# Two transformer blocks in float32: weight slabs rounded six ahead, last squares summed on TensorE, decay levels handed over one by one, and three slabs in step at five stage heads

### What is the reference?

```python
# block 1
h = rmsnorm(x, g_pre[0]) * (1 + sc1) + sh1
x = x + 0.5 * gt1 * rmsnorm(swiglu(h, w_gu1, w_dn1), g_post[0])      # stage 0, "ffn"
h = rmsnorm(x, g_pre[1]) * (1 + sc2) + sh2
x = x + gt2 * rmsnorm(token_mixer(h, ...), g_post[1])                # stage 1, "mix1"
h = rmsnorm(x, g_pre[2]) * (1 + sc3) + sh3
x = x + 0.5 * gt3 * rmsnorm(swiglu(h, w_gu2, w_dn2), g_post[2])      # stage 2, "ffn"
# block 2
u = modulate(rmsnorm(h, norm1), sh1, sc1);  h = h + 0.5 * gt1 * swiglu(u, ffn1_w_in, ffn1_w_out)   # stage 3, "ffn"
u = modulate(rmsnorm(h, norm2), sh2, sc2);  h = h + gt2 * (mixed @ w_out)                          # stage 4, "mix2"
u = modulate(rmsnorm(h, norm3), sh3, sc3);  h = h + 0.5 * gt3 * swiglu(u, ffn2_w_in, ffn2_w_out)   # stage 5, "ffn"
return rmsnorm(h, final_norm)

# token_mixer: gated linear attention of 4 heads (q, k, v, decay), then forgetting attention of 16 heads
log_a = log_sigmoid(a_low @ w_a2 + b_a) / 16
S_t = diag(exp(log_a_t)) S_{t-1} + k_t v_t^T ;  o_t = q_t S_t        # per head, causal
```

### What was edited?

- The two spare slabs of the next stage are fetched, rounded and differenced before the last six slabs of an ffn stage (before the last two of a mixer stage), ahead of those slabs, instead of after them. `order` gives the new sequence for the counts that the engines wait on.
- GpSimd adds five of the eight squared tiles of a half (the running sum is in tile 4); TensorE's partition sum then takes tiles 4 to 7. ScalarE makes the squares of the first half ahead of the last output half in three-slab stages.
- VectorE and ScalarE finish the first half's norm before the second half's residual sum is turned into its scale.
- At the five stage heads after the first, the first three slabs go over the K-tiles in step, the fourth follows by itself; before it was two in step and two behind.
- In the first mixer the decay logits are computed after the third slab, ScalarE takes head 0's logarithm by itself, query and key are evacuated ahead of it, and the sums of the other three heads are put between the picks of head 0. `lax` moves into the upper half of `oal`, apart from `vtok`, `adiag` and `ac0`.
- The seven levels signal one by one, from difference to exponential to product to score. The distances of the next head come behind the sum `osum` of this one, their exponentials on both sides of the key's evacuation.
- The loads of `lmask`, `segm` and of the second mixer's constants go from ScalarE's queue to SyncE's. `pre` (the modulation columns) is made at the start of the output tiles.

```diff
@@ -125,6 +125,19 @@
 AHEAD = 6
 ONCE = [6, 7]
 SPARES = [*range(RING, AHEAD), *spare_slabs()]
+EARLY = {c: 2 if kind.startswith("mix") else 6 for (_, c, _, _), (kind, _, _, _) in zip(plan(STAGES)[0][1:], plan(STAGES)[0])}
+
+
+def order(c, n=0):
+
+    if n:
+        return order(c + n) - n
+    for head, early in EARLY.items():
+        if head - early <= c <= head:
+            return c + SPARE
+        if head < c <= head + SPARE:
+            return c - 1 - early
+    return c
 
 
...
@@ -483,18 +494,33 @@
...
                 with sp.Fori(0, runs) as i:
                     for s in range(RING):
                         c = at + s
                         sp.wait_ge(slab_done, c - RING + 1 + RING * i)
                         sp.dma_start(raw[slot(c)][:], W[ds(c + RING * i, 1)].rearrange("a p k n -> p (a k) n"))\
                           .then_inc(raw_in[slot(c)], 16)
-                at += RING * runs
-                while at < min(first + 8, n_slabs):
-                    fetch(at)
-                    at += 1
+                for c in range(at + RING * runs, early):
+                    fetch(c)
+                if first == n_slabs:
+                    break
+                for z in range(SPARE):
+                    c = first + 1 + z
+                    sp.dma_start(raw[slot(c)][:], W[c]).then_inc(raw_in[slot(c)], 16)
+                for c in [*range(early, first + 1), *range(first + 1 + SPARE, first + 6)]:
+                    fetch(c)
+                if kind == "mix1":
+                    for dst, name in ((lmask, "lmask"), (segm, "segm")):
+                        sp.dma_start(dst[:], A[name]).then_inc(m1_in, 16)
+                if kind == "mix2":
+                    for dst, name in ((w1, "w1"), (w2, "w2"), (cpe, "cpe"), (causal, "causal"), (cmask, "cmask"), (cvalid, "cvalid")):
+                        sp.dma_start(dst[:], A[name]).then_inc(m2_in, 16)
+                for c in range(first + 6, first + 8):
+                    fetch(c)
+                at = first + 8
             for h in range(2):
                 for n in range(0, KT, 1 + h):
...
 
             def sum_squares(b, half):
 
-                hc, done = halves(half), 14 * (b - 1) + 7 * half
-                for n in range(KT):
+                hc, done = halves(half), 8 * (b - 1) + 4 * half
+                for n in range(KT - 3):
                     pool.wait_ge(sx_done, 8 + 16 * (b - 1) + 8 * half + n + 1)
                     if n:
...
             for b, (_, first, _, _) in enumerate(phases[1:] + [("end", n_slabs, 0, 0)], 1):
-                runs = (first - at) // RING
+                early = first - EARLY.get(first, 0)
+                runs = (early - at) // RING
                 with pool.Fori(0, runs) as i:
                     for s in range(RING):
                         low(at + s, RING, i)
-                for c in range(at + RING * runs, min(first + 3, n_slabs)):
+                for c in range(at + RING * runs, early):
                     low(c)
-                at = first + 3
+                if first == n_slabs:
+                    break
+                for c in [*range(first + 1, first + 1 + SPARE), *range(early, first + 1)]:
+                    low(c)
                 if TWO[b]:
                     sum_squares(b, 0)
-                if at < n_slabs:
-                    low(at)
-                    at += 1
+                low(first + 1 + SPARE)
                 if TWO[b]:
                     sum_squares(b, 1)
-
+                at = first + 2 + SPARE
 
         @block.scalar
...
@@ -574,10 +602,10 @@
                 nc.scalar.activation(rcol[:, col:col + n], (sums or ST)[:, col:col + n], ACT.Sqrt, scale=1.0 / D, bias=epsc[:, 0:1])\
                     .then_inc(std_done, 1)
 
-            def split_h(p, half):
+            def split_h(p, half, tiles=range(KT)):
 
                 b, v = PRE_MOD[p]
-                for n in range(KT):
+                for n in tiles:
                     act.wait_ge(u_done, 16 * p + 8 * half + n + 1)
                     nc.scalar.activation(hh[:, n, halves(half)], scratch(n), ACT.Identity,
                                          bias=mod[:, b, 24 * v + n:24 * v + n + 1]).then_inc(hh_done, 1)
...
@@ -601,8 +632,8 @@
                         if t == 0:
                             act.wait_ge(post_ready, b)
                         nc.scalar.activation(y[:, t], src, ACT.Identity, scale=post_g[:, t:t + 1]).then_inc(acc_free[(m + t) % 2], 1)
-                for z in range(per == 1, 3):
-                    high(nxt + z)
+                if per > 1:
+                    high(nxt)
 
...
@@ -635,22 +666,26 @@
...
+                    now = KT if per > 1 else 5
                     new_squares(b, 0, range(now))
-                    out_halves(b, c, m, 1)
-                    new_squares(b, 0, range(now, KT - 1))
-                    std(ev + 1, 2)
-                    new_squares(b, 0, range(KT - 1, KT))
-                    std(ev + 2, 4, sums=SC1)
+                    if per == 1:
+                        out_halves(b, c, m, 1)
+                        new_squares(b, 0, range(now, KT))
+                    std(ev + 1, 4)
+                    if per > 1:
+                        out_halves(b, c, m, 1)
+                    split_h(b, 0, range(0, 3))
+                    std(ev + 2, 2)
+                    split_h(b, 0, range(3, 5))
                     high(c + 3)
-                    split_h(b, 0)
+                    split_h(b, 0, range(5, KT))
                     new_squares(b, 1)
-                    std(ev + 3, 6)
+                    std(ev + 3, 6, sums=SC1)
                     table(func)
                     split_h(b, 1)
                 elif b < LAST:
+                    split_h(b, 0)
                     high(c + 3)
-                    split_h(b, 0)
                     out_halves(b, c, m, 1)
                     std(ev + 1, 2)
...
@@ -701,37 +736,41 @@
             def mix1(c, m, _):
 
                 act.wait_ge(slab_done, c)
-                act.wait_ge(h_done, 16 * 2)
-                for dst, name in ((lmask, "lmask"), (segm, "segm")):
-                    act.dma_start(dst[:], A[name]).then_inc(m1_in, 16)
-
                 step(c, ahead=False)
                 nc.scalar.activation(nar[:], bank(m)[0:48, :], ACT.Copy).then_inc(acc_free[m % 2], 1)
+                gla_query(c + 1, m + 1, 0, ahead=False)
                 high(c + 4)
+                gla_key(c + 1, m + 1, 0)
+
+                def logits(h):
+                    act.wait_ge(la_ready, h + 1)
+                    b = COLS["b_a"] + h
+                    nc.scalar.activation(lax[:, h], (SC0, SC1, OV, ST)[h][:], ACT.Identity, bias=cols[:, b:b + 1]).then_inc(la_x, 1)
+
+                logits(0)
+                act.wait_ge(la_x, 1)
+                chain.link(nc.scalar.activation(lt4[:, 0], lax[:, 0], ACT.Abs))
+                chain.link(nc.scalar.activation(lt4[:, 0], lt4[:, 0], ACT.Exp, scale=-1.0))
+                nc.scalar.activation(lt4[:, 0], lt4[:, 0], ACT.Ln, bias=1.0).then_inc(la_l, 1)
+                for h in range(1, HG):
+                    logits(h)
+                gla_value(c + 1, m + 1, 0, 0)
                 tile_evacuated(act, m)
                 chain.link(nc.scalar.activation(nar2[32:48, :], nar[32:48, :], ACT.Identity,
                                                 bias=cols[32:48, COLS["b_f"]:COLS["b_f"] + 1]))
                 chain.link(nc.scalar.activation(nar[32:48, :], nar2[32:48, :], ACT.Abs))
+                act.wait_ge(la_x, HG)
+                chain.link(nc.scalar.activation(lt4[:, 1:HG], lax[:, 1:HG], ACT.Abs))
+                chain.link(nc.scalar.activation(lt4[:, 1:HG], lt4[:, 1:HG], ACT.Exp, scale=-1.0))
+                chain.link(nc.scalar.activation(nar[32:48, :], nar[32:48, :], ACT.Exp, scale=-1.0))
                 c, m = c + 1, m + 1
-                gla_key(c, m, 0)
-                for h in range(HG):
-                    act.wait_ge(la_ready, h + 1)
-                    b = COLS["b_a"] + h
-                    nc.scalar.activation(lax[:, h], (SC0, SC1, OV, ST)[h][:], ACT.Identity, bias=cols[:, b:b + 1]).then_inc(la_x, 1)
-                gla_value(c, m, 0, 0)
-                act.wait_ge(la_x, HG)
-                chain.link(nc.scalar.activation(lt4[:], lax[:], ACT.Abs))
-                chain.link(nc.scalar.activation(lt4[:], lt4[:], ACT.Exp, scale=-1.0))
-                chain.link(nc.scalar.activation(nar[32:48, :], nar[32:48, :], ACT.Exp, scale=-1.0))
-                nc.scalar.activation(lt4[:, 0], lt4[:, 0], ACT.Ln, bias=1.0).then_inc(la_l, 1)
+                gla_value(c, m, 0, 1)
+                gla_exponentials(0)
                 nc.scalar.activation(lt4[:, 1:HG], lt4[:, 1:HG], ACT.Ln, bias=1.0).then_inc(la_l, 1)
                 nc.scalar.activation(nar[32:48, :], nar[32:48, :], ACT.Ln, bias=1.0).then_inc(la_l, 1)
-                gla_query(c, m, 0, ahead=False)
-                gla_value(c, m, 0, 1)
-                gla_exponentials(0)
```

(175 more changed lines are left out.)

12 lines of the change are left out of this document (5 added, 7 removed).

### Where does the old version spend its time?

One profiled execution on the slowest core, in us unless ns is written; L12 is line 12 of the kernel. 1 busy time (PEld: TensorE's weight loads), 2 busy tenths in 40 slices (PEclk: granted clock), 3 DMA queues, 4 the chain that ended last, 5 costly groups with the idle time before them and its releaser, 6 DMA issues.

```text
span 2756.7 us, 36017 instructions
## 1 busy us (share of the span) xinstructions
PE 2636.0 (96%) x12868; PEld 2135.4 (77%) x12868; DVE 1170.4 (42%) x2091; ACT 997.9 (36%) x1577; POOL 1045.6 (38%) x460
## 2 busy tenths in 40 slices
PE   6999997999999999999998999999999999999998
PEld 4788886777777688888888888888666667888887
DVE  6645225665444225644315553122444456522212
ACT  4222335343454444333324322222454335322221
POOL 0444452233333245444444544452121224344443
PEclk9999997999999899999999999998999999999999
DMA  6655331112222234355532554332111222232332
GB/s 262 213 187 197 126 107 42 54 62 78 84 84 84 79 97 138 115 193 196 175 106 87 191 195 137 100 121 77 44 43 61 83 71 92 77 98 92 99 106 93
DMA packets 78569, 313.31 MB, mean 114 GB/s; under 512 B 9072, under 2 KB 11888, under 8 KB 69008
## 3 DMA queue, kind: packets, MB, share of 16 engines
q1 hardware_dynamic: 64368, 234.91, 25.8%
q10 hardware_dynamic: 14112, 77.17, 7.9%
HBM read 309.91 MB, written 2.13 MB: 113 GB/s over the span
## 4 chain that ended last, share of the span: by engine, by line
PE 79%; DVE 11%; issue 6%; ACT 3%; DMA 1%; POOL 1%; ACTq 0%; DVEq 0%; SPq 0%; POOLq 0%
PE bank L1689 22%; PE bank L1691 22%; PE bank L1690 22%; PE bank L1728 2%; PE bank L1730 1%; PE bank L1729 1%; DVE h_lo L1133 1%; PE pair L1961 1%; PE bank L1971 1%; PE bank L2116 1%; PE bank L1979 1%; DVE adiag L1367 1%; DVE lev L1349 1%; ACT h_hi L582 1%; PE bank L2100 1%
## 5 line engine op out<-in xcount | busy, mean ns | idle before, releaser
L510 POOL TENSOR_TENSOR w_lo<-raw,w_hi 128x1024 fp32r<-128x1024 f32 x414 | 1014.6, 2453 | 1649.6 <-ACT w_hi L552 1589.5
L1689 PE MATMUL bank<-h_hi,w_hi 128*128 128x512 f32 x2064 | 834.9, 405 | 25.1 <-DVE lev L1350 11.5
L552 ACT ACTIVATE w_hi<-raw 128x1024 fp32r<-128x1024 f32 x420 | 444.4, 1059 | 1140.1 <-PE bank L1691 1105.6
L1691 PE MATMUL bank<-h_hi,w_lo 128*128 128x512 f32 x2064 | 807.4, 391 | 0.0
L1690 PE MATMUL bank<-h_lo,w_hi 128*128 128x512 f32 x2064 | 806.3, 391 | 0.0
L1689 PEld LDWEIGHTS bank<-h_hi,w_hi 128*128 128x128 f32 x2064 | 390.3, 189 | 120.0 <-issue 16.5
L1691 PEld LDWEIGHTS bank<-h_hi,w_lo 128*128 128x128 f32 x2064 | 388.9, 188 | 83.1
L1690 PEld LDWEIGHTS bank<-h_lo,w_hi 128*128 128x128 f32 x2064 | 390.0, 189 | 77.6 <-issue 4.1
L1689 PE MATMUL bank<-act_hi,w_hi 128*128 128x512 f32 x616 | 239.6, 389 | 0.0
L1690 PE MATMUL bank<-act_lo,w_hi 128*128 128x512 f32 x616 | 239.6, 389 | 0.0
L1691 PE MATMUL bank<-act_hi,w_lo 128*128 128x512 f32 x616 | 239.6, 389 | 0.0
(11 more groups left out here) (387 smaller groups left out, 3085.7 us busy)
## 6 DMA issues: line engine op xcount, KB each, us to landing
raw<-slabs_dram SPq DMA_DIRECT2D x420, 512.0 KB, 3.5
adaw<-ada_dram ACTq DMA_DIRECT2D x62, 1024.0 KB, 6.9
ada<-ada_dram SPq DMA_DIRECT2D x8, 1024.0 KB, 20.3
x<-xt_dram SPq DMA_DIRECT2D x4, 512.0 KB, 7.8
adaw<-ada_dram SPq DMA_DIRECT2D x2, 1024.0 KB, 24.4
fneg<-fneg_scratch ACTq DMA_DIRECT2D x4, 512.0 KB, 3.5
sq<-fneg_scratch ACTq DMA_DIRECT2D x4, 512.0 KB, 3.4
w<-w_dram ACTq DMA_DIRECT2D x1, 2048.0 KB, 8.6
```

The source lines that it names most:

```text
L510: nc.gpsimd.tensor_tensor(wl[s][:], raw[s][:], wh[s][:], ALU.subtract).then_inc(lo_done, 1)
L552: nc.scalar.activation(wh[s][:], raw[s][:], ACT.Copy).then_inc(hi_done, 1)
L1689: MM(out, wh[s][:, k], a, start=first and j == 0, stop=False)
L1691: ins = MM(out, wl[s][:, k], a, start=False, stop=end and j == len(tiles) - 1)
```

### What were the times without the change?

| | |
|---|---|
| median of 3 runs | 2761.14 us (2757.67 to 2764.49) |
| the profiled execution | 2758.52 us, span 2756.7 us, mean granted TensorE clock 0.976 |
| TensorE busy (PE) | 2636.0 us, 96% of the span |
| VectorE (DVE) / ScalarE (ACT) / GpSimd (POOL) busy | 1170.4 / 997.9 / 1045.6 us |
| chain that ended last | PE 79%, DVE 11%, issue 6%, ACT 3%, DMA 1%, POOL 1% |
| HBM traffic | 309.91 MB read, 113 GB/s over the span |

### What was predicted before the run?

The prediction took TensorE to bound the kernel nearly everywhere, with gains only where it waits. Its terms, 15 + 5 + 6 + 5 - 3 + 4 + 2 = 34 us less, gave 2727 us, between 2708 and 2746.

### Did it help?

Change in run time: -0.32%.

The changed kernel takes 2753.36 us (median of 11 runs, 2749.22 to 2755.7), the kernel before 2761.14 us beside it. The ratio is 0.9968, with a 95% interval of 0.9956 to 0.9979: 7.8 us or 0.3% faster. The forecast was 2727 us, in a range of 2708 to 2746 us.

A forecast was written before the change was run, and what follows sets the result against it.

The forecast's parts named there:

- opening of the first mixer: First mixer's start: about 15 us of TensorE waiting for level factors and query goes, and faster projections give 5 us more.
- stage heads: Heads of the stages: 6 us less for `h_lo`, 5 less for squares, 3 more for added matmuls, 2 less by clock.
- the `osum` step: First mixer's attention heads: taking the sum before the next head's distances returns 4 of 5.3 us of waiting for `osum`.
- a higher clock: Stage heads: fewer gaps may let TensorE's clock run higher, for 2 us less.
- the waits for `h_lo`: Stage heads: TensorE waits 11.1 us in all; three slabs in step should take away some 6 us.
- the way to the other side: Later distances delay levels of heads 1 to 3, new order delays ring slabs; near 2775 us, slower given 0.03.
- the earlier rounding of the spare slabs: Spare slabs of the next stage: rounding them earlier was priced at nothing.
- TensorE's waits for GpSimd's sums of squares: Stage heads: waits of 4.5 and 3.3 us; three GpSimd additions fewer per half take away some 5 us.
- 3 us for the matmuls: Stage heads: 18 added pairs of one-column matmuls for the squares cost about 3 us.

### Why was the prediction wrong?

The forecast was 34 us less and the kernel took 7.8 us less. The direction was right; the sum failed on two orders of instructions that the forecast had read only as gains. Term by term, from the start times of TensorE's weight matmuls in the two profiled executions (6.6 us apart):

| | forecast | measured |
|---|---|---|
| opening of the first mixer: waits and clock | 15 + 5 less | 14.8 less |
| stage heads: `h_lo`, squares, added matmuls, clock | 6 + 5 - 3 + 2 = 10 less | 10.4 more at the three boundaries with a norm on both sides, 12.8 less at the two with one norm |
| attention heads 2 to 4: wait for `osum` | 4 less | 5.9 more |
| everything else | 0 | 4.7 more |

The step that failed first is the stage heads: the forecast counted the waits that would shrink there and put nothing down for the work that now stands behind the head's matmuls. The second is the `osum` step: it priced one wait and not the chain of the next head's levels.

**The main cause: the second half's partition sum stands behind the head's matmuls, which cost 21.5 us.** At the three boundaries with a norm on both sides the change starts the head sooner but puts the sum of the last output half two K-tiles into its matmuls, the spreading of its scale behind the sixth K-tile, and ScalarE's square root of it in the middle of the `h_hi` tiles (not behind the first half's norm, as the list of changes says). The trace of the changed kernel shows what follows, at the boundary after stage 1 (start us, us, engine, line, operation, operands, count, idle before and its releaser):

```profile
1096.14 0.49 DVE L1163 SCALAR_TENSOR_TENSOR pair<-x,small,pair 128x256 f32<-128x256 f32 x1 [0.81 <-PE pair L1773]
...
1098.47 0.47 ACT L610 ACTIVATE h_hi<-pair,mod 128x256 fp32r<-128x256 f32 x1 [0.95 <-DVE pair L1163]
...
1103.28 0.99 PE L1754 MATMUL bank<-ones,sq 128*128 128x1 f32 x4
...
1104.30 0.26 ACT L602 ACTIVATE small<-bank,small 128x2 f32<-128x2 f32 x1 [5.36 <-PE bank L1754]
1104.46 0.47 ACT L610 ACTIVATE h_hi<-bank,mod 128x256 fp32r<-128x256 f32 x1
1104.96 0.48 DVE L1172 SCALAR_TENSOR_TENSOR h_lo<-bank,mod,h_hi 128x256 fp32r<-128x256 f32 x1 [5.50 <-ACT h_hi L610]
...
1110.93 0.60 PE L1773 MATMUL bank<-ident,small 128*128 128x128 f32 x4
1111.57 0.43 DVE L1187 TENSOR_TENSOR pair<-y,bank 128x256 f32<-128x256 f32 x1 [1.51 <-PE bank L1773]
```

ScalarE stands 5.36 us at the square root (L602), because TensorE's sum (L1754) comes behind 18 matmuls of the head. VectorE then waits 5.50 us for the `h_hi` that stands behind it in ScalarE's order. TensorE still has K-tiles and works them off, and only behind the sixth spreads the scale (L1773); this is what releases the second half's residual (L1187) last, after another 1.51 us of waiting. Two things thus held the residual back side by side, the norm's stall and the late spreading, and the run with the sum ahead took both away, so it doesn't part them. From the first half's norm to the second half's residual it takes 15.4 us (1096.14 to 1111.57). Before the change it took 7.5 us:

```profile
1104.99 0.49 DVE L1124 SCALAR_TENSOR_TENSOR pair<-x,small,pair 128x256 f32<-128x256 f32 x1 [1.32 <-PE pair L1723]
...
1112.48 0.43 DVE L1146 TENSOR_TENSOR pair<-y,bank 128x256 f32<-128x256 f32 x1
```

So a norm that begins 8.9 us sooner has its second half's residual begin 0.9 us sooner. And 5.4 of the 8.9 us were there when the boundary began, so within the boundary the residual comes later than before. With the sum ahead of the head's matmuls, and the steps that hang on it sooner, the kernel took 2731.8 us, 21.5 us less, and in the profiled executions just these three boundaries are 21.6 us shorter. It is enough to bring them 11 us below their length before the change.

**Half clock makes it longer, in the stretch where the order matters.** The granted clock before and after at the boundary after stage 1, in two stretches of 10 us: length, busy of PE, PEld, DVE, ACT, POOL, then PEclk, DMA share and GB/s. Before:

```profile
1095.00:1105.00 10.00, 6.40 (x41) 5.57 (x39) 3.80 (x14) 4.82 (x13) 5.59 (x8) 0.79 0.33 105
1105.00:1115.00 10.00, 8.44 (x54) 8.44 (x55) 9.26 (x24) 4.29 (x11) 2.36 (x2) 0.70 0.01 2
```

After:

```profile
1095.00:1105.00 10.00, 8.01 (x38) 7.82 (x39) 3.23 (x9) 2.10 (x6) 0.00 (x0) 0.55 0.00 0
1105.00:1115.00 10.00, 10.00 (x69) 10.00 (x69) 7.36 (x21) 4.15 (x9) 3.62 (x3) 0.77 0.00 0
```

TensorE has just waited for the first half's sum, and the head's first K-tiles run at 1.2 GHz. Their 256-column matmuls start 0.21 us apart, and 0.12 us apart once the clock is back at 2.4 GHz. The 18 matmuls ahead of the sum therefore take 4.0 us (the first starts at 1097.71 us, the sum at 1101.71 us). The Trainium skill, "TensorE: Matmul & The Clock Gate", section "Wait — 56ns, not 53.3ns?", gives the start-to-start time on a cold array as the number of columns over 1.2 GHz, by which 256 columns are an estimated 0.21 us. The trace agrees, with its 0.21 us. The forecast had priced a higher clock as a gain of 2 us at the heads; the mean over the span fell from 0.976 to 0.971.

**Three slabs in step was neither a gain nor a loss at these three heads that the runs resolve.** The forecast took 6 us off the waits for `h_lo`, on the grounds that two slabs end a K-tile before the next one comes. The waits measured 10.7 us where they were 11.1 us. With the sum ahead, two in step took 2729.2 us and three in step 2731.8 us, ratios of 0.9875 (0.9857 to 0.9893) and 0.9888 (0.9867 to 0.9909): no difference that the runs resolve. The waits for `h_lo` were 7.2 us with two in step and 6.4 us with three; with the sum where the change puts it they were 13.2 and 10.7 us. So the third slab in step takes 0.8 to 2.5 us off these waits, not 6 us, and the place of the sum takes more. With three in step alone taken back, in the changed kernel as it stands, the time fell by 16.5 us; that run taken by itself would have blamed the wrong part, as its gain is gone once the sum stands ahead.

**The opening of the first mixer was read right, and sized too large.** The forecast was 15 us of waiting and 5 us of clock. Both waits (10.3 us for the level factors and 5.2 us for the query) went, and the stretch is 14.8 us shorter. Part of the waiting came back as the wait for the first head's picks, 3.9 us from 455 to 500 us. The levels' products on VectorE still precede the picks. The opening was not run by itself, so what each of its changes brought is open.

**The sum before the distances lost where it was to gain 4 us.** The wait for `osum` did fall, from 5.3 to 1.9 us, but heads 2 to 4 became 5.9 us longer. The forecast had named a delay of these heads' levels only as the way to the other side, with no term in the sum. With the distances and exponentials put back, the kernel took 2738.7 us, 14.7 us less. The chain on VectorE from `rstd` to the next head's first level shows why. In the changed kernel (start us, us, engine, line, operation, operands, count, idle before):

```profile
554.84 3.35 DVE L1424 RECIPROCAL rstd<-rstd 128x512 f32<-128x512 f32 x1 [1.43 <-ACT rstd L872]
558.23 1.41 DVE L1428 SCALAR_TENSOR_TENSOR og<-bank,small,rstd 128x512 f32<-128x512 f32 x2
559.67 3.24 DVE L1434 TENSOR_TENSOR og<-og,sr 128x512 f32<-128x512 f32 x2
563.63 1.29 DVE L1439 TENSOR_TENSOR oa_lo<-og,oa_hi 128x512 fp32r<-128x512 f32 x2 [0.72 <-ACT oa_hi L879]
...
565.57 2.20 DVE L1396 TENSOR_TENSOR lev<-lev,gq 128x256 f32<-128x256 f32 x1
```

With the old order put back:

```profile
551.89 3.35 DVE L1424 RECIPROCAL rstd<-rstd 128x512 f32<-128x512 f32 x1 [3.12 <-ACT rstd L874]
555.28 1.41 DVE L1428 SCALAR_TENSOR_TENSOR og<-bank,small,rstd 128x512 f32<-128x512 f32 x2
556.73 1.29 DVE L1434 TENSOR_TENSOR og<-og,sr 128x512 f32<-128x512 f32 x2
558.19 1.29 DVE L1439 TENSOR_TENSOR oa_lo<-og,oa_hi 128x512 fp32r<-128x512 f32 x2 [0.17 <-ACT oa_hi L879]
...
560.13 2.39 DVE L1396 TENSOR_TENSOR lev<-lev,gq 128x256 f32<-128x256 f32 x1
```

From `rstd` to the first product it is 10.7 us in the changed kernel and 8.2 us with the old order. Of the 2.5 us, the later `oa_hi` makes 0.5 to 0.6 us: ScalarE has the next head's exponentials in hand there. The longer gating (3.24 against 1.29 us) makes 2.0 us. It starts at 559.67 us, 0.3 us into a subtraction of GpSimd's:

```profile
559.35 2.41 POOL L536 TENSOR_TENSOR w_lo<-raw,w_hi 128x1024 fp32r<-128x1024 f32 x1 [3.68 <-ACT w_hi L580]
```

With the old order the gating starts at 556.73 us, as such a subtraction (554.40 to 556.80 us) ends. The Trainium skill, "SBUF — State Buffer", section "Who interferes with whom", says that a VectorE instruction with two inputs in SBUF contends with a GpSimd instruction that reads SBUF. The gating reads `og` and `sr`, the subtraction `raw` and `w_hi`, all in SBUF; the gating that started inside the subtraction took 3.24 us and the one that met its end 1.29 us, which agrees with it. No run isolated it.

The other 2.2 us by which the head is longer than with the old order lie behind the first product (26.6 us from it to the head's last pick, 24.4 us with the old order). There TensorE stands at the picks of heads 2, 3 and 4 for 5.8, 2.9 and 2.9 us, and runs at half clock behind each, here behind the first two (0.50 and 0.51, the number behind the count of POOL):

```profile
526.00:532.00 6.00, 5.28 (x22) 5.02 (x23) 2.25 (x7) 0.00 (x0) 0.00 (x0) 0.50 0.00 0
581.00:584.00 3.00, 3.00 (x14) 2.71 (x13) 0.73 (x2) 0.00 (x0) 0.00 (x0) 0.51 0.00 0
```

All this makes a head 52.2 us long (from the last pick of one head at 540.02 us to that of the next at 592.18 us) against 47.5 us with the old order and 50.3 us before the change.

**The fifth slab had no price.** The forecast put the earlier rounding of the spare slabs at nothing and named late slabs only as a way to the other side. But with three slabs in step the first bank is full only when the head has one slab left, and the first unit's products must still come ahead of the fifth slab's rounding. TensorE waits 2.0, 2.7 and 2.0 us for it behind three heads. With that rounding moved to the boundary the waits are gone and the kernel took 2743.4 us, 10.0 us less than the changed kernel.

**Two boundaries with one norm gave 12.8 us, which the forecast had not seen.** Its terms for the stage heads were read from waits of which hardly any stand here (1.5 of the 11.1 us for `h_lo`, and none of those for the squares' sums). At the boundaries after stages 3 and 4, where nothing is pushed behind the head's first K-tiles, the waits of 2.8 us for `ks_lo` and of 4.1 us for a square are gone, and the two stretches are 6.5 and 6.3 us shorter. Which part of the change brings that was not tried.

**The squares on TensorE were mis-sized in both parts.** The forecast took 5 us off TensorE's waits for GpSimd's sums of squares and added 3 us for the matmuls, a figure with no row behind it. The waits went from 7.8 us (4.5 and 3.3) to 6.0 us (4.8 and 1.2), 1.8 us less. The six sums, each from its first matmul record to the end of its last, took 4.0 us in all before and 12.2 us after, some 8 us more. What the shift did shorten is the chain of VectorE: after stage 1 the first half's residual to its norm takes 8.9 us (1087.29 to 1096.14) where it took 11.9 us (1093.07 to 1104.99), and the late partition sum behind it gave that back. The shift of the squares was not run by itself, so how much of the 3 us is GpSimd's fewer additions and how much ScalarE's order is open.

With both orders put right, the sum ahead of the head's matmuls and the distances and exponentials back, the kernel took 2716.7 us, 36.6 us less than the changed kernel (ratios to the kernel before of 0.9829 and 0.9968). The two edits alone gave 21.5 and 14.7 us, so the losses are separate and add up as far as the runs resolve.

### What carries over to other kernels?

When a change moves a reduction to a later place in TensorE's order, follow each engine that has the reduction's next step in the middle of its own list: the cost is not the reduction but all that stands behind its consumer. Price the matmuls ahead of it at the clock that the stretch really has; behind a wait it was half here (256-column matmuls 0.21 us apart and not 0.12 us). When taking one part back wins much, repeat it with the other suspect mended, since here the 16.5 us that two slabs in step won vanished when the sum stood right.

### What did the runs show of the hardware?

In the first mixer's attention heads TensorE's granted clock went to half behind single idle pieces of 5.8, 2.9 and 2.9 us in the changed kernel (0.50 from 526 to 532 us, 0.51 from 581 to 584 us, 0.50 from 632 to 635 us). One of 1.9 us, for `osum` at the end of head 4, was followed by 0.57 from 652 to 656 us; before the change the same wait of 1.9 us left the clock at 1.00 from 655 to 665 us. Before the change TensorE waited in the same heads in pieces of 1.9 us or less, 12.8 us in all from 500 to 660 us against 14.4 us, and the clock was 1.00 in every stretch of 30 us from 500 to 650 us. The length of a piece doesn't decide it alone: with the old order of distances and exponentials put back, a piece of 3.3 us before head 2's picks left the clock at 1.00 from 515 to 530 and from 530 to 545 us. The forecast counted idle time in sum; these rows show that like sums can cost differently, and don't show what decides it.
